# A hybrid attention and state-space layer: first-level scores from transposed key weights, values from token-major input, and the attention gates after the key scores

## The chip, the cores and the metric

The kernel runs on the 8 cores of one Trainium2 chip. The cores share no data: each computes 64 of the 512 positions (core c has positions c, c+8, c+16, ...) and reads all weights itself. The metric is the device time of the slowest core in microseconds.

## What is computed

```python
h = rms_norm(x, norm_mix_pre)                       # x: 512 x 2048, fp32
q, k, v, u, gate_a, gate_s = split(h @ w_in)        # q, k, v: 12 heads of 128; u: 1024
for g, (window, dilation) in enumerate(((128, 1), (512, 4), (2048, 16))):   # "levels"
    o[g], lse[g] = dilated_window_attention(q, k, v of heads 4g..4g+3, window, dilation)
attn = sum_g softmax(lse)[g] * o[g]                 # = one softmax over the keys of all levels
y = gelu(s5_ssm(u))                                 # 64 groups, 64 complex states each, scan over positions
ssm_branch = (y @ w_glu_v) * sigmoid(y @ w_glu_g)
merged = sigmoid(gate_a) * (attn @ w_attn_up) + sigmoid(gate_s) * ssm_branch
x = x + rms_norm(merged @ w_out, norm_mix_post)
h = rms_norm(x, norm_ffn_pre)                       # FFN width 5632
x = x + rms_norm((silu(h @ w_gate) * (h @ w_up)) @ w_down, norm_ffn_post)
```

The first level (dilation 1) looks at all 512 positions of a core's local order, the second at 128 of them, the third at the core's own 64.

## The kernel before

**Weights as pieces.** Every weight matrix is cut into pieces of 1 MB (128 partitions x 2048 fp32: four row tiles of 512 columns). A product with a core's own 64 positions takes one piece at a time (`own_piece`, L532 on): 4 matmuls, each with a 128x64 stationary tile of positions and 512 weight columns moving, even and odd ones in the two halves of the array (L566). Pieces that belong to the same 512 output columns form a chunk; behind each chunk come an eviction by ScalarE (`evict`) and a fold on TensorE (`fold_chunk`, L589) that adds the two halves and turns them. The chunks of the second level's keys and values (`C_K1`, `C_V1`) use 128x128 stationary tiles (L562).

**Heavy pieces.** What needs all 512 positions is a product of full width: u (8 pieces), the keys of level one (4) and its values (4). These 16 heavy pieces are split by ScalarE and VectorE into a high and a low part (`split_hi`, `split_lo`), as the input x is (`a_both`), and each quarter of a heavy piece costs 12 matmuls of 128x512 in three products (`heavy_quarter`, L528).

**Order.** A table, `OWN_IN_GROUP`, sets how many own pieces stand among the quarters of each of the 16 heavy pieces. `unit_order` makes one list of units from it, and every engine walks that list: TensorE computes a unit, ScalarE and VectorE split for later ones, and the hops (8 batches of the state-space tables: two sets of 4 transposes, L605, then 32 matmuls, L615) and the scan on VectorE stand at fixed units. After the last heavy piece the attention runs (`attention_scores`, softmax, `turn_probs`, `attention_out`), then the pieces of the GLU, of `w_attn_up`, `w_out` and the FFN: 228 pieces in all.

**Slots and queues.** SyncE issues all piece loads in order (L473), each behind a wait for its slot. While the heavy pieces run, own pieces have 4 slots and heavy ones 2; the other 11 (eight under `a_both`) come free at its end, so from there 17 pieces can be ahead. SyncE's queue also has the loads of u (`load_u`, L457), which is stored to memory and read back transposed; ScalarE's queue has only its stores (L821).

Of the kernel before, what the change touches and what calls it, by code (L numbers as in the profile page):

```python
# [28 lines left out]
P = 128  # L29
# [16 lines left out]
KEYS = SEQ + 2 * OWN + OWN  # L46
# [19 lines left out]
FRONT_CHUNKS = 15  # L66
M_GLU = 4 * FRONT_CHUNKS
M_UP = M_GLU + 16
M_OUT = M_UP + 4
M_FFN = M_OUT + 16  # L70
M_DOWN = M_FFN + 8 * FFC
PIECES = M_DOWN + 4 * FFC
C_K1, C_V1, C_Q, C_K2, C_V2 = 8, 9, 10, 13, 14
C_GLU, C_UP, C_OUT = 15, 23, 27
# [7 lines left out]
M_FREE = sum(OWN_IN_GROUP)  # L82

# [5 lines left out]
def unit_order():  # L89

    order, m = [], 0
    for h, n in enumerate(OWN_IN_GROUP):
        for half in range(2):
            order += [("q", h, 2 * half), ("q", h, 2 * half + 1)]
            more = n - n // 2 if half else n // 2
            order += own_units(m, more)
            m += more
    return order + own_units(M_FREE, PIECES - M_FREE)

# [4 lines left out]

SQUARES_AT = (AT["q", 0, 3], AT["q", 1, 1], AT["q", 1, 3], AT["q", 2, 1])
# [3 lines left out]
BATCH_EVERY = 5  # L109
FIRST_HOPS = (AT["q", 5, 0], AT["q", 8, 3])  # L110
U_LOAD_AFTER = [sum(OWN_IN_GROUP[:4 * c + 4]) + 4 for c in range(2)]
# [3 lines left out]
def hop_at(s):  # L115


    for half, first in enumerate(FIRST_HOPS):
        batch, part = divmod(s - first, BATCH_EVERY)
        if 0 <= batch < HALF and part < 3:  # L120
            return 3 * (HALF * half + batch) + part
    return None


def chunk_of(m):

    if m < M_GLU:
        return m // 4, m % 4, 4
    if m < M_UP:
        return C_GLU + (m - M_GLU) // 2, (m - M_GLU) % 2, 2  # L130
    if m < M_OUT:
        return C_UP + m - M_UP, 0, 1
    if m < M_FFN:
        return C_OUT + (m - M_OUT) // 4, (m - M_OUT) % 4, 4
    if m < M_DOWN:
        return C_FFN + (m - M_FFN) // 4, (m - M_FFN) % 4, 4
    return C_DOWN + (m - M_DOWN) // FFC, (m - M_DOWN) % FFC, FFC


C_WIDE = C_UP  # L140


def ended_at(s):

    if 0 <= s < len(UNITS) and UNITS[s][0] == "p":
        n, k, of = chunk_of(UNITS[s][1])
        return n if k == of - 1 else None
    return None


def last_piece(n):
    return [m for m in range(PIECES) if chunk_of(m)[0] == n][-1]

# [12 lines left out]
DIL_KB = 120  # L166
A_KB = tuple(range(0, 64, 8))
# [3 lines left out]
DIL_SLOT, K_SLOT = RAW_KB.index(DIL_KB), RAW_KB.index(KEY_KB)  # L171


def freed_by_heavy(slot):

    kb = RAW_KB[slot]
    if kb in A_KB:
        return HEAVY - 4 + kb // 16
    return HEAVY - 2 + HEAVY_RAW_KB.index(kb) if kb in HEAVY_RAW_KB else HEAVY - 1


def own_slots():

    free_at = []
    for slot in range(len(RAW_KB)):
        if slot < OWN_RAW:
            free_at.append(slot - 10)
        elif slot == DIL_SLOT:
            free_at.append(AT["p", M_GLU - 1])
        elif slot == K_SLOT:  # L190
            free_at.append(AT["p", M_FREE] + 5)
        else:
            free_at.append(AT["q", freed_by_heavy(slot), 3])
    prev = {}
    found = []
    for m in range(PIECES):
        slot = min(range(len(RAW_KB)), key=lambda s: free_at[s])
        found.append((slot, prev.get(slot, -1)))
        free_at[slot] = AT["p", m]
        prev[slot] = m  # L200
    return found
# [5 lines left out]
def load_order():  # L207

    order = [("h", 0), ("x", 0), ("x", 1), ("h", 1), ("x", 2), ("x", 3)]
    m = 0  # L210
    for h in range(2, HEAVY + 1):
        n = OWN_IN_GROUP[h - 1]
        ahead = min(n, 3)
        order += own_units(m, ahead) + ([("h", h)] if h < HEAVY else []) + own_units(m + ahead, n - ahead)
        m += n
    return order + own_units(M_FREE, PIECES - M_FREE)


LOADS = load_order()
# [11 lines left out]
def loads_into(load):  # L231

    return sum(1 for x in LOADS[:LOADS.index(load) + 1] if slot_of(x) == slot_of(load) and x not in TILEWISE)
# [19 lines left out]
SCAN_PARTS = (LAG - 1) + LAG // 2 + 4  # L253
SCAN_AT = tuple(first + BATCH_EVERY * (HALF - 1) + 3 for first in FIRST_HOPS)
assert SCAN_AT[1] + SCAN_PARTS <= OUTPUT_HOP


def scan_at(s):

    for half, first in enumerate(SCAN_AT):  # L260
        if first <= s < first + SCAN_PARTS:
            return half, s - first
    return None
# [5 lines left out]
def build(nc, A, out):  # L269
    ctx = ExitStack()  # L270
    with ctx:
# [19 lines left out]
        def arrived(load, k=0):  # L291
# [4 lines left out]
        k0_t = at_kb("k0_t", 128, [P, HEADS, SEQ])  # L296
        v0 = at_kb("v0", 136, [P, SEQ // P, HEADS * P])
# [6 lines left out]
        bl = [at_kb(f"bl{i}", kb, [P, BP, 2, LAG, CH]) for i, kb in enumerate((152, 191.5))]  # L304
# [4 lines left out]
        c_raw = at_kb("c_raw", 164, [P, 2, PAIRS, CH])  # L309
# [3 lines left out]
        p_t = [at_kb(f"p_t{i}", kb, [P, 6, P]) for i, kb in enumerate((172, 155))]  # L313
# [15 lines left out]
        slopes = at_kb("slopes", 205, [P, 2 * GROUPS])  # L329
# [6 lines left out]

        dist = at_kb("dist", 144, [P, KEYS])
        sc = [at_kb(f"sc{i}", kb, [P, KEYS]) for i, kb in enumerate((147, 152))]
# [33 lines left out]
        u_ev, u_kept, k0_ev, v0_ev = sem("u_ev"), sem("u_kept"), sem("k0_ev"), sem("v0_ev")  # L372
        u_stored = [sem(f"u_stored{t}") for t in range(4)]
        u_in = [sem(f"u_in{c}") for c in range(2)]
# [6 lines left out]
        scores, neg_max, exped, normed, probs_t, probs_c, heads, at_made = (  # L381
            sem(n) for n in ("scores", "neg_max", "exped", "normed", "probs_t", "probs_c", "heads", "at_made"))
# [25 lines left out]
        def _(sp):  # L408
# [14 lines left out]

            def slot_is_free(load):
                kind, i = load
                if kind == "h" and i > 1:
                    sp.wait_ge(heavy_done, 4 * (i - 1))
                if kind == "p":
                    slot, prev = RAW_SLOTS[i]
                    if prev >= 0:  # L430
                        sp.wait_ge(piece_done, prev + 1)
                    elif slot < OWN_RAW:
                        x_is_used(slot)
                    elif slot == K_SLOT:
                        sp.wait_ge(heads, 2)
                    elif slot == DIL_SLOT:
                        sp.wait_ge(piece_done, M_GLU)
                    else:
                        sp.wait_ge(heavy_done, 4 * freed_by_heavy(slot) + 4)

            def source(load):
                kind, i = load
                return A["x_t"][:, 2048 * i:2048 * i + 2048] if kind == "x" else A["wh" if kind == "h" else "w"][i]
# [4 lines left out]

            def load_u(c):

                for t in range(4):
                    sp.wait_ge(u_stored[t], 16 * (c + 1))
                if c:
                    sp.wait_ge(w_made, HALF)
                for lag in range(LAG):
                    col = OWN * CLASSES.index(LAG - 1 - lag)
                    sp.dma_start(u_all[CH * lag:CH * lag + CH, :, :],  # L457
                                 u_d[512 * c:512 * c + 512, col:col + OWN].rearrange("(g i) n -> i g n", i=CH)
                                 ).then_inc(u_in[c], 16)
# [6 lines left out]
            for load in LOADS[2:]:  # L466
# [7 lines left out]
                for c in range(2):  # L474
                    if load == ("p", U_LOAD_AFTER[c]):
                        load_u(c)
# [3 lines left out]
                if load == ("p", 12):  # L480
                    sp.dma_start(c_raw[:], A["ssm_c"]).then_inc(c_in, 16)
                if load == ("p", M_FREE - 3):
                    sp.wait_ge(y_made, 1)
                    sp.dma_start(dist[:], A["dist"]).then_inc(late_in, 16)
                if load == ("p", M_OUT + 6):
                    sp.wait_ge(heads, 2)
# [7 lines left out]
        def _(pe):  # L494
            def heavy_quarter(h, k):

                c, q = h // 4, h % 4
                if h:
                    pe.wait_ge(lo_ready, 4 * h + k + 1)
                    if c == 0:  # L500
                        pe.wait_ge(x_lo, 4 * q + k + 1)
                wh, wl = (w[:, :].rearrange("p (k n) -> p k n", n=512) for w in (heavy_high, heavy_low[h % 2]))
                xh, xl = a_both[:, 4 * q + k, 0, :], a_both[:, 4 * q + k, 1, :]
                first, last = q == 0 and k == 0, q == 3 and k == 3
                if h == 0:
                    pe.wait_ge(hi_ready, k + 1)
                    pe.wait_ge(x_hi, k + 1)
                    for t in range(4):
                        nc.tensor.matmul(ps[:, t, :], wh[:, k, P * t:P * t + P], xh, start=first, stop=False)  # L509
                    pe.wait_ge(x_lo, k + 1)  # L510
                    for t in range(4):
                        nc.tensor.matmul(ps[:, t, :], wh[:, k, P * t:P * t + P], xl, start=False, stop=False)
                    pe.wait_ge(lo_ready, k + 1)
                    for t in range(4):
                        mm = nc.tensor.matmul(ps[:, t, :], wl[:, k, P * t:P * t + P], xh, start=False, stop=False)
# [931 lines left out]
```

## Time and profile before

| | |
|---|---|
| median of 3 runs | 900.26 us (898.29 to 915.05) |
| the profiled execution | 897.15 us, its span on the slowest core (core 4) 895.6 us |
| TensorE busy | 760.2 us (85%), 3692 matmul records |
| VectorE, ScalarE, GpSimd busy | 198.1, 136.5, 91.6 us |
| memory traffic | 267.58 MB, mean 299 GB/s |

In the records an fp32 matmul stands twice, one in the split type once. In the windows view a row has the stretch, its length, then the busy time (and count) of matmuls, weight loads, VectorE, ScalarE and GpSimd, the granted clock of TensorE as a share of full speed, the DMA share and GB/s. Durations of single matmuls overlap; what a group costs is the distance between starts, or its entry in the chain of waits.

### The profile page before, as it was taken

The page shows a single profiled execution, that of the slowest core. Times are in us where ns is not written, and L with a number is a line of the kernel's source. Part 1 is how long each engine was busy: PE and PEld are TensorE (multiplying, and loading weights), DVE is VectorE, ACT ScalarE, POOL GpSimd, SP SyncE. Part 2 cuts the span into 40 slices and gives each one's busy share as a digit, 9 for nine tenths or more (in the row PEclk, how much of TensorE's full clock was granted, in tenths as well). Part 3 has the DMA queues.
Part 4 walks back from the last instruction along what each step waited for, and adds up shares of the span by engine and source line. Part 5 has one row for each costly group of instructions (what it writes and reads, how often), then busy time and mean ns, then how long its engine had stood idle before and what let it go on. Part 6 is the DMA issues. An engine that isn't in the chain of part 4 may idle for free.

```text
span 895.6 us, 10477 instructions; the slowest of 8 cores (882.2 to 895.6 us)
## 1 busy us (share of the span) xinstructions
PE 760.2 (85%) x3692; PEld 387.3 (43%) x3692; DVE 198.1 (22%) x458; ACT 136.5 (15%) x225; POOL 91.6 (10%) x104
## 2 busy tenths in 40 slices
PE   6999999998999968999999799777677776676674
PEld 5555656555565535665544333222222222222121
DVE  4444210188313883112011400000000000000001
ACT  6431111200112011213211111000000000000001
POOL 0058233500322000000000200000000000000000
PEclk9888888898999998999799799999999999999998
DMA  8967998587988995799999999999999999999993
GB/s 247 326 209 247 301 280 276 188 285 248 251 275 268 294 331 163 203 320 341 342 340 333 338 347 335 337 344 342 337 341 341 344 335 340 343 341 335 340 340 101
DMA packets 48818, 267.58 MB, mean 299 GB/s; under 512 B 13824, under 2 KB 14336, under 8 KB 17408
## 3 DMA queue, kind: packets, MB, share of 16 engines
q1 hardware_dynamic: 47616, 264.81, 90.8%
q10 hardware_dynamic: 1152, 2.10, 0.6%
q8 instruction: 32, 0.52, 0.2%
q14 instruction: 18, 0.15, 0.0%
HBM read 264.26 MB, written 2.62 MB: 298 GB/s over the span
## 4 chain that ended last, share of the span: by engine, by line
PE 52%; DMA 20%; SPq 19%; DVE 5%; issue 2%; ACT 1%; DVEq 0%; ACTq 0%
PE ps L566 20%; PE ps L528 18%; DMA raw<-w 18%; SPq L473 18%; PE ps L589 4%; PE ps L562 3%; DMA raw<-wh 2%; SPq L446 1%; PE ps L615 1%; PE ps L605 1%; DVE s_t L1145 1%; PE ps L695 1%; PE ps L685 1%; PE ps L509 1%; PE ps L625 1%
## 5 line engine op out<-in xcount | busy, mean ns | idle before, releaser
L566 PE MATMUL ps<-raw,h_st 128*64 128x512 f32 x704 | 169.5, 611 | 59.1 <-DMA raw<-w 53.1
L528 PE MATMUL ps<-a_both,heavy_high 128*128 128x512 f32 x352 | 122.1, 430 | 0.0
L566 PE MATMUL ps<-raw,f_st 128*64 128x512 f32 x352 | 85.8, 601 | 41.5 <-DMA raw<-w 41.2
L566 PEld LDWEIGHTS ps<-raw,h_st 128*64 128x64 f32 x704 | 50.6, 139 | 160.1 <-issue 159.3
L566 PE MATMUL ps<-raw,h_dil 128*64 128x512 f32 x416 | 106.4, 652 | 0.0
L528 PEld LDWEIGHTS ps<-a_both,heavy_high 128*128 128x128 f32 x352 | 70.8, 208 | 27.4 <-issue 14.6
L589 PEld LDWEIGHTS ps<-fold,ev 128*128 128x128 f32 x432 | 55.4, 199 | 44.6 <-issue 44.0
L931 DVE TENSOR_TENSOR heavy_low<-raw,heavy_high 128x512 fp32r<-128x512 f32 x64 | 46.5, 741 | 125.4 <-ACT heavy_high L750 123.5
L528 PE MATMUL ps<-a_both,heavy_low 128*128 128x512 f32 x176 | 73.6, 418 | 0.0
L566 PEld LDWEIGHTS ps<-raw,f_st 128*64 128x64 f32 x352 | 25.1, 136 | 96.8 <-issue 96.6
L589 PE MATMUL ps<-fold,ev 128*128 128x64 f32 x432 | 61.6, 288 | 6.0 <-ACT ev L780 6.0
L1016 DVE TENSOR_TENSOR f_st<-ps,act_t 128x256 f32<-128x256 f32 x11 | 4.7, 425 | 233.3 <-PE ps L589 233.3
L566 PEld LDWEIGHTS ps<-raw,h_dil 128*64 128x64 f32 x416 | 28.7, 146 | 54.7 <-issue 54.4
L528 PE MATMUL ps<-heavy_high,a_both 128*128 128x512 f32 x128 | 44.0, 411 | 8.3 <-DVE k_t L960 8.3
L750 ACT ACTIVATE heavy_high<-raw 128x512 fp32r<-128x512 f32 x64 | 38.4, 624 | 53.7 <-PE ps L528 28.5
L780 ACT ACTIVATE ev<-ps,rstd 128x512 f32<-128x512 f32 x22 | 15.1, 688 | 183.6 <-PE ps L566 182.2
L1336 POOL TENSOR_TENSOR og<-og,rs_n 128x320 f32<-128x320 f32 x1 | 1.2, 1237 | 387.5 <-DVE rs_n L1119 387.5
L528 PEld LDWEIGHTS ps<-a_both,heavy_low 128*128 128x128 f32 x176 | 36.5, 207 | 7.9
L780 ACT ACTIVATE ev<-ps 128x512 f32<-128x512 f32 x20 | 12.0, 600 | 182.5 <-PE ps L566 182.5
L1007 DVE TENSOR_TENSOR og<-ps,gains 128x256 f32<-128x256 f32 x8 | 3.4, 425 | 161.6 <-ACT sq L799 161.6
L528 PEld LDWEIGHTS ps<-heavy_high,a_both 128*128 128x128 f32 x128 | 24.9, 194 | 20.2 <-issue 14.8
L1308 POOL TENSOR_TENSOR bl<-ptmp 128x512 f32<-128x512 f32 x16 | 20.4, 1274 | 121.8 <-PE ps L605 120.2
(183 smaller groups left out, 602.1 us busy)
## 6 DMA issues: line engine op xcount, KB each, us to landing
raw<-w SPq DMA_DIRECT2D x227, 1024.0 KB, 28.6
raw<-wh SPq DMA_DIRECT2D x15, 1024.0 KB, 10.8
raw<-x_t SPq DMA_DIRECT2D x3, 1024.0 KB, 13.1
u_d<-u_st ACTq DMA_DIRECT2D x8, 256.0 KB, 10.6
u_all<-u_d SPq DMA_DIRECT2D x16, 128.0 KB, 7.4
raw<-wh SPq DMA_DIRECT2D x4, 256.0 KB, 7.3
raw<-x_t SPq DMA_DIRECT2D x4, 256.0 KB, 7.3
raw<-w SPq DMA_DIRECT2D x4, 256.0 KB, 26.3
```

Of the source, the lines that this page charges most:

```text
L446: sp.dma_start(raw[slot_of(load)][:, tile_cols(k)], source(load)[:, tile_cols(k)]).then_inc(tile_in[load][k], 16)
L473: sp.dma_start(raw[slot][:, :], source(load)).then_inc(raw_in[slot], 16)
L509: nc.tensor.matmul(ps[:, t, :], wh[:, k, P * t:P * t + P], xh, start=first, stop=False)
L528: mm = nc.tensor.matmul(ps[:, t, :], st, mv, start=first and i == 0, stop=last and i == 2)
L562: mm = nc.tensor.matmul(o, h_dil[:, 4 * j + k, :], w[:, k, :], start=first and k == 0, stop=last and k == 3)
L566: mm = nc.tensor.matmul(o[rows, :], own(4 * j + k), w[:, k, :], start=first and k < 2, stop=last and k >= 2)
L589: mm = nc.tensor.matmul(t_bank(n)[:, OWN * i:OWN * i + OWN], src[:, P * i:P * i + P], fold[:, :], start=True, stop=True)
L605: mm = nc.tensor.transpose(ps[:, 7, P * e:P * e + P], bl[b % 2][:, e, part, :, :].rearrange("p s c -> p (s c)"), ident[:, :])
L750: nc.scalar.activation(heavy_high[:, cols], raw[slot_of(("h", h))][:, cols], ACT.Copy).then_inc(hi_ready, 1)
L780: nc.scalar.activation(dst, ps[:, 4 + n % 2, :], ACT.Copy, scale=scale).then_inc(ev_done, 1)
L931: tt(heavy_low[h % 2][:, cols], raw[slot_of(("h", h))][:, cols], heavy_high[:, cols].bitcast(F32), ALU.subtract).then_inc(lo_ready, 1)
L1308: tt(bl[b % 2][:, :, ri, :, :], t0, t1, op).then_inc(bl_ready, 1)
```

## The change

**Level-one keys.** The heavy product for the keys is gone. With q of the four heads at hand, `key_states` multiplies the key weights, stored transposed (4 pieces, "key"), by q: 8 units g of 8 matmuls, 128x128 stationary, 64 columns moving, fp32. ScalarE and VectorE split the result (`state_high`, `state_low`), and `key_scores` multiplies it by the input kept in `a_both`: 8 units s of 12 matmuls with 256 or 384 columns moving. The queries are taken in two halves of 32, of which the first needs only 256 of the keys.

**Level-one values.** The heavy product for the values is gone too. `token_sums` multiplies the input in token-major order (a new input `x_tok`, 4 more loads of 1 MB, "token") by the probabilities (8 units x, each 2 x (256 + 3 x 128) columns, fp32), ScalarE copies the sums (16 copies of 128x256), and a chunk `C_VO` of 4 pieces multiplies them by the value weights, 16 matmuls of 128 columns each in place of 4 of 512.

**Order.** 8 heavy pieces remain, all of u, the last 4 cut differently (256 columns of two halves of the rows, with the same number of matmuls). `OWN_IN_GROUP` puts 44 own pieces among them. The chunks are reordered: the 16 pieces of the attention gates (`C_A`) stand behind the units g and s, and the scores of the other levels and the softmax beside them. The stream has 240 entries, 4 of them tokens.

**Slots and queues.** Up to the units g the own slots are the same 4; each unit s frees one slot under `a_both`. The loads of heavy pieces from the third on, of u and of `ssm_c` go from SyncE's queue to ScalarE's. u is stored and loaded in three parts, and the scan has three parts of 16, 8 and 8 pairs; the second and third stand at every unit from the second g on.

```diff
-HEAVY = 16
-OWN_IN_GROUP = (0, 2, 3, 6, 5, 5, 6, 6, 7, 7, 7, 6, 3, 3, 2, 2)
+HEAVY = 8
+OWN_IN_GROUP = (0, 2, 3, 6, 8, 8, 9, 8)
...
+    order += [("g", 0, 0), ("g", 0, 1)]
+    for i in range(8):
+        order += [("s", i // 2, i % 2)] + ([("g", (i + 2) // 2, i % 2)] if i < 6 else [])
+    order += own_units(M_KEY + 4, M_TOKEN - M_KEY - 4)
+    order += [("x", 0, 0), ("x", 0, 1)]
+    for j in range(4):
+        order += ([("x", j + 1, 0)] if j < 3 else []) + own_units(M["own", C_VO, j], 1)
+        order += [("x", j + 1, 1)] if j < 3 else []
+    return order + own_units(M_GLU, PIECES - M_GLU)
...
+            def key_states(j, i):
...
+                for a in range(2):
+                    o = ps[:, i, 256 * a:256 * a + 256].rearrange("p (x h n) -> p x h n", x=HALVES, h=HEADS)
+                    for head in range(HEADS):
+                        mm = nc.tensor.matmul(o[:, :, head, :], w[:, head, P * (2 * i + a):P * (2 * i + a) + P],
+                                              q_t[:, head, :], start=True, stop=True)
+                mm.then_inc(g_made, 1)
...
+            def key_scores(j, i):
+
+                pe.wait_ge(g_low, 2 * j + i + 1)
...
+                        for r, (st, mv) in enumerate(((hi, planes[0]), (hi, planes[1]), (lo, planes[0]))):
+                            mm = nc.tensor.matmul(ps[:, 2 + x, 0:KEY_COLS[x]], st, mv[:, blocks, :, :],
+                                                  start=kt == 0 and r == 0, stop=kt == KT - 1 and r == 2)
+                mm.then_inc(keys_done, 1)
...
+            def token_sums(j, i):
...
+                    nc.tensor.matmul(ps[:, i, at:at + 256], x[:, 1, cols], p0_t[:, 1:3, :], start=a == 0,
+                                     stop=False)
+                    nc.tensor.matmul(ps[:, i, at:at + P], x[:, 0, cols], p0_t[:, 0, :], start=False, stop=False)
...
+                    elif n == C_VO:
+                        for head in range(HEADS):
+                            cols = slice(P * head, P * head + P)
+                            mm = nc.tensor.matmul(o[rows, cols], px[:, j % 2, k, head, :], w[:, k, cols],
...
+            def load_u(c):
+
+                first, n = U_HEAVY[c]
+                for t in range(first % 4, first % 4 + n):
+                    act.wait_ge(u_stored[t], 16 * (c > 0) + 16)
...
+            def load_heavy(h):
+
+                slot = slot_of(("h", h))
+                act.dma_start(raw[slot][:, :], A["wh"][h]).then_inc(raw_in[slot], 16)
...
+            def state_high(j, i):
+                act.wait_ge(g_made, 2 * j + i + 1)
+                nc.scalar.activation(g_hi[:, i, :, :].rearrange("p a n -> p (a n)"), ps[:, i, :], ACT.Copy
+                                     ).then_inc(g_high, 1)
```

TensorE, before, where the heavy product of the level-one values begins (`heavy_high` and `heavy_low` are the split weights, `raw` a weight slot, `h_dil` the positions):

```order
L528 MATMUL ps<-a_both,heavy_low_62 128x512
L566 MATMUL ps<-raw_45,h_dil 64x512 x4
L566 MATMUL ps<-raw_46,h_dil 64x512 x4
L566 MATMUL ps<-raw_47,h_dil 64x512 x4
L528 MATMUL ps<-heavy_high,a_both 128x512
L528 MATMUL ps<-heavy_low_61,a_both 128x512
L528 MATMUL ps<-heavy_high,a_both 128x512 x2
L528 MATMUL ps<-heavy_low_61,a_both 128x512
L528 MATMUL ps<-heavy_high,a_both 128x512 x2
L528 MATMUL ps<-heavy_low_61,a_both 128x512
```

This goes on for 16 quarters, with own pieces between. TensorE, changed, behind the last heavy quarter (`q_t` is q, `g_hi` and `g_lo` are its split products):

```order
L614 MATMUL ps<-raw_44,h_dil 64x512 x4
L614 MATMUL ps<-raw_45,h_dil 64x512 x4
L614 MATMUL ps<-raw_46,h_dil 64x512 x4
L614 MATMUL ps<-raw_47,h_dil 64x512 x4
L632 MATMUL ps<-q_t,raw_44 128x2x32 x8
L683 MATMUL ps<-ev,fold 64x512
L632 MATMUL ps<-q_t,raw_44 128x2x32 x8
L648 MATMUL ps<-a_both,g_hi 128x256 x2
L648 MATMUL ps<-a_both,g_lo 128x256
L648 MATMUL ps<-a_both,g_hi 128x384 x2
```

Four own pieces stand behind the last heavy quarter, and then the units g and s alternate; nothing of full 512 columns in the split type follows.

ScalarE, before, around the first stores of u (`ev` is the eviction of a chunk, `sig` a gate, `gt` a table copy of a hop):

```order
L821 DMA u_d<-u_st 128x512 x4
L750 ACTIVATE heavy_high<-raw_48 128x512 x2
L780 ACTIVATE ev<-ps,rstd_c 128x512
L787 ACTIVATE sig_a<-ps 128x256
L750 ACTIVATE heavy_high<-raw_49 128x512 x3
L780 ACTIVATE ev<-ps,rstd_c 128x512
L750 ACTIVATE heavy_high<-raw_49 128x512
L814 ACTIVATE gt<-ps 128x4x128
L787 ACTIVATE sig_a<-ps 128x256
L814 ACTIVATE gt<-ps 128x4x128
```

ScalarE, changed, at the same place:

```order
L910 DMA u_d<-u_st 128x512 x4
L837 ACTIVATE heavy_high<-raw_48 128x512 x2
L934 DMA raw_49<-wh 128x2048
L867 ACTIVATE ev<-ps,rstd_c 128x512
L923 DMA u_all<-u_d 16x32x64 x8
L876 ACTIVATE sig_s<-ps 128x256
L903 ACTIVATE gt<-ps 128x4x128 x2
L837 ACTIVATE heavy_high<-raw_49 128x512 x2
L867 ACTIVATE ev<-ps,rstd_c 128x512
L876 ACTIVATE sig_s<-ps 128x256
L903 ACTIVATE gt<-ps 128x4x128 x2
```

The load of a heavy piece (`raw<-wh`) and the eight loads of `u_all` now stand in ScalarE's order, the latter between an eviction and the first table copies.

SyncE, changed, where the fourth key piece has been issued:

```order
L512 DMA raw_46<-w 128x2048
L512 DMA raw_47<-w 128x2048
L518 DMA dist<-dist 128x1024
L512 DMA raw_44<-w 128x2048
L512 DMA raw_50<-w 128x2048
L512 DMA raw_51<-w 128x2048
L512 DMA raw_45<-w 128x2048
L512 DMA raw_52<-w 128x2048
L512 DMA raw_53<-w 128x2048
```

Behind `dist` follow the gate pieces, the first of them into slots under `a_both` (50 to 57) as the units s free them, others into the four own slots (44 to 47).

## Rows read from the trace of the kernel before

**Rows 1.** Spans of the cores and TensorE's granted clock (cores view).

```profile
core 2: 882.2 us, clock 0.971
...
core 4: 895.6 us, clock 0.941
```

**Rows 2.** Core 4 by stretches: length, busy per engine, clock, DMA share, GB/s (windows view).

```profile
0.00:93.30 93.30, 85.16 (x331) 51.74 (x331) 42.15 (x80) 38.18 (x55) 35.41 (x60) 0.85 0.82 259
93.30:179.20 85.90, 85.90 (x460) 52.77 (x462) 11.04 (x16) 15.54 (x29) 29.70 (x26) 0.81 0.87 260
179.20:201.60 22.40, 22.40 (x102) 12.57 (x98) 19.76 (x49) 2.11 (x4) 0.63 (x1) 1.00 0.90 285
201.60:303.00 101.40, 98.53 (x502) 58.41 (x500) 46.56 (x129) 16.10 (x29) 18.69 (x15) 0.97 0.91 265
303.00:403.20 100.20, 90.60 (x522) 57.03 (x522) 43.10 (x118) 17.77 (x28) 0.00 (x0) 0.97 0.82 259
403.20:873.60 470.40, 368.16 (x1742) 150.96 (x1740) 31.09 (x64) 44.28 (x78) 4.92 (x2) 0.97 1.00 340
```

**Rows 3.** Bytes moved (page, section 2).

```profile
DMA packets 48818, 267.58 MB, mean 299 GB/s; under 512 B 13824, under 2 KB 14336, under 8 KB 17408
```

**Rows 4.** Chain of waits, 84 to 150 us, at clock 0.81: start, us, what.

```profile
93.27 6.52 PE ps L528 x24
99.79 4.36 PE ps L566 x16
104.15 1.23 PE ps L589 x8
...
121.58 0.52 PE ps L605 x4
...
129.12 1.07 PE ps L615 x32
```

**Rows 5.** Chain of waits of the whole execution, at clock 1.00; last transfer at the end.

```profile
234.52 3.44 PE ps L562 x8
...
249.97 2.75 PE ps L528 x12
...
357.16 3.58 PE ps L566 x16
...
855.30 25.95 DMA raw<-w
```

**Rows 6.** Timeline of TensorE, 188 to 192 us, clock 1.00: a fold of 4 matmuls.

```profile
189.53 1.10 PE L589 MATMUL ps<-fold,ev 128*128 128x64 f32 x8
190.56 1.94 PE L566 MATMUL ps<-raw,h_dil 128*64 128x512 f32 x8
```

**Rows 7.** Transfers issued from 93 to 180 us: KB each, median us to landing.

```profile
raw<-w SPq DMA_DIRECT2D x16, 1024.0 KB, 8.6
raw<-wh SPq DMA_DIRECT2D x3, 1024.0 KB, 9.9
```

**Rows 8.** Weight pieces issued from 93 to 180 us, issue to landing (line view, L473).

```profile
DMA to landing us min/median/max: 4.8/9.4/17.2
```

**Rows 9.** Timeline of SyncE, 84 to 125 us: the issues of u_all.

```profile
103.13 12.34 SPq L457 DMA_DIRECT2D u_all<-u_d  x8
```

**Rows 10.** Groups by line and shape, to 420 us: busy, mean ns, idle before.

```profile
L931 DVE TENSOR_TENSOR heavy_low<-raw,heavy_high 128x512 fp32r<-128x512 f32 x64 | 46.5, 741 | 125.4 <-ACT heavy_high L750 123.5 <-DVE s_t L1145 1.4 <-DVE s_t L1161 0.4
...
L1140 DVE TENSOR_TENSOR scan_t<-lam,s_t 128x256 f32<-128x256 f32 x14 | 9.0, 642 | 1.0 <-DVE s_t L1037 0.3
...
L1141 DVE TENSOR_TENSOR scan_t<-lam,s_t 128x128 f32<-128x128 f32 x14 | 5.9, 419 | 0.0
```

More of the change, by code:

```diff
@@ L63 @@
 ROUND = 12582912.0
[L66 to L74, printed above, removed]
+C_S, C_Q, C_K2, C_K1, C_V1, C_V2, C_A, C_VO = 0, 4, 7, 8, 9, 10, 11, 15
+C_GLU, C_UP, C_OUT = 16, 24, 28
 C_FFN = C_OUT + 4
@@ L77, with pieces_of, stream @@
 CHUNKS = C_DOWN + 4
-HEAVY = 16
-OWN_IN_GROUP = (0, 2, 3, 6, 5, 5, 6, 6, 7, 7, 7, 6, 3, 3, 2, 2)
-M_FREE = sum(OWN_IN_GROUP)
+C_WIDE = C_UP
+C_KEYS = C_A
+def pieces_of(n):
+    return 2 if C_GLU <= n < C_UP else 1 if C_UP <= n < C_OUT else FFC if n >= C_DOWN else 4
+def stream():
+    order = [("own", n, j) for n in range(C_KEYS) for j in range(4)]
+    order += [("key", j) for j in range(4)]
+    order += [("own", n, j) for n in range(C_KEYS, C_VO) for j in range(4)]
+    for j in range(4):
+        order += [("token", j), ("own", C_VO, j)]
+    return order + [("own", n, j) for n in range(C_GLU, CHUNKS) for j in range(pieces_of(n))]
+STREAM = stream()
+PIECES = len(STREAM)
+M = {piece: m for m, piece in enumerate(STREAM)}
+M_KEY, M_TOKEN, M_GLU = M["key", 0], M["token", 0], M["own", C_GLU, 0]
+M_OUT, M_FFN, M_DOWN = (M["own", c, 0] for c in (C_OUT, C_FFN, C_DOWN))
+U_HEAVY = ((0, 4), (4, 2), (6, 2))
+HEAVY = 8
+OWN_IN_GROUP = (0, 2, 3, 6, 8, 8, 9, 8)
+assert sum(OWN_IN_GROUP) == M_KEY
 def own_units(first, n):
@@ L204 @@
 RAW_SLOTS = own_slots()
[L207 to L219, printed above, removed]
+LOADS = [("h", 0), ("x", 0), ("x", 1), ("h", 1), ("x", 2), ("x", 3)] + own_units(0, PIECES)
 TILEWISE = (("h", 0), ("x", 0), ("p", PIECES - 1))
@@ L231, in loads_into @@
 def loads_into(load):
-    return sum(1 for x in LOADS[:LOADS.index(load) + 1] if slot_of(x) == slot_of(load) and x not in TILEWISE)
+    kind, i = load
+    if kind == "h":
+        return i // 2 + (i % 2)
+    heavies = sum(1 for h in range(1, HEAVY) if OWN_RAW + h % 2 == slot_of(load))
+    return heavies + sum(1 for x in LOADS[:LOADS.index(load) + 1]
+                         if x[0] != "h" and slot_of(x) == slot_of(load) and x not in TILEWISE)
 def split_step(h, k):
@@ L505, in heavy_quarter @@
[L505 to L515, printed above, removed]
+                if 0 < h < 4:
+                    pe.wait_ge(x_lo, 4 * h + k + 1)
@@ new lines, in token_sums @@
+            def token_sums(j, i):
+                act.wait_ge(px_made, 2 * j + i + 1)
+                if j >= 2:
+                    act.wait_ge(piece_done, own_up_to(M["own", C_VO, j - 2]))
+                for a in range(2):
+                    k = 2 * i + a
+                    kt = 4 * j + k
+                    ins = nc.scalar.activation(
+                        px[:, j % 2, k, :, :].rearrange("p h (x n) -> p x h n", x=HALVES),
+                        ps[:, i, 256 * a:256 * a + 256].rearrange("p (x h n) -> p x h n", x=HALVES, h=HEADS),
+                        ACT.Copy, scale=gains[:, 0, kt:kt + 1])
+                ins.then_inc(px_ev, 1)
```

644 lines of the change are left out of this document (370 added, 274 removed).

## The prediction

> **What bounds the kernel now.** I read the cores first: core 4 is the slowest, with a mean granted clock of 0.941; core 2, at 0.971, ends 13 us earlier [rows 1]. Then the stretches of core 4 [rows 2]. From 403.2 us the DMA share is 1.00 at 340 GB/s, while TensorE is busy 368 of 470 us: this part is bound by bytes. Before it, DMA runs at 259 to 285 GB/s and TensorE is busy nearly all the time: this part is bound by TensorE. The chain of waits agrees: 93 to 150 us is matmuls end to end [rows 4], the end is a weight transfer [rows 5]. The granted clock is 0.81 until about 179 us, then near 1.00 with short dips [rows 2]. So the time is that at which TensorE stops holding loads back, plus the remaining bytes at 340 GB/s, plus a tail.
>
> I set this against the run itself. By 403.2 us the stretches moved 24.2 + 22.3 + 6.4 + 26.9 + 26.0 = 105.7 MB [rows 2]. Of 267.58 MB [rows 3] remain 161.9, at 340 GB/s 476.1 us; 403.2 + 476.1 = 879.3, so the tail is 16.3 us (outputs and the last norm).
>
> **Prices**, at clock 0.81 and 1.00. A heavy quarter of 12: 3.26 (6.52 for 24) and 2.75. An own piece: 2.18 and 1.79. A fold: 1.23 and 1.03 (start to start). A set of 4 transposes 0.52, the hop's last step 1.07, so a batch 2.1, at full clock 1.75. A piece with 128x128 stationary tiles: 3.44 at full clock [rows 4, 5, 6].
>
> **Removed.** 32 heavy quarters: 88 us at full clock. 8 heavy loads of 1 MB.
>
> **Added before the bytes take over.** Up to 93.3 us both programs hold the same TensorE work (groups of 0, 2, 3, 6 own pieces), so heavy piece 4 starts there. From there I add up TensorE:
> - Piece 4: 4 quarters 13.0, 8 own 17.4, 2 folds 2.5, 1 1/2 batches 3.2: 36.1, to 129.4 us.
> - Piece 5: 13.0 + 17.4 + 2.5 + 2 1/2 batches 5.3: 38.2, to 167.6.
> - Piece 6 at full clock: 11.0, 5 own 9.0, 4 pieces of C_K1 13.8, folds 2.1, 2 batches 3.5: 39.4. The 11.6 us until 179.2 do 9.4 of it; the rest ends at 209.2.
> - Piece 7: 11.0 + 4 of C_V1 13.8 + 4 own 7.2 + a fold's transposes 0.4 = 32.4, to 241.6.
>
> To this I add 4 us of stalls, bounded by 0 and 12.3. SyncE needed 12.34 us to issue the eight u_all loads [rows 9]; in the change ScalarE issues them, and behind them in its order wait a table copy that TensorE needs for the next set of transposes, and the splits of piece 5. TensorE has some 8 us of other work before that copy, so 2 to 4 us come through. The later parts are half as large. TensorE reaches the key products at T = 245.6 us.
>
> The own loads still have 4 slots. A slot's round is the landing plus a piece: 8.6 + 2.2 = 10.8 us [rows 7], or 2.7 us a piece, and the groups need one in 4.5 (piece 5: 38.2 over 8, plus a heavy load). At the longest landing, 17.2 us [rows 8], it is 4.9 a piece: about the pace of TensorE. So no stall in the sum, and this is the first place to look for one. The Trainium skill (DMA: Bandwidth & Descriptors, on issuing engines) says that transfers issued by different engines run on the same 16 DMA engines and interleave. By that rule a heavy load from ScalarE's queue delays the own ones in flight by its own time. That is still inside the 17.2 us, and the sum would stay.
>
> **Bytes left at T.** Landed by then: 4 x, 8 heavy, 44 own pieces, about 1.4 key pieces, 57.4 x 1.0486 = 60.2 MB; three quarters of u's 4.2 MB and a last store, 3.7; ssm_b and the rest 1.1: 65.0. The total is 267.58 + 4 pieces (252 loads against 248) + 0.16 for the larger dist = 271.9. Left: 206.9 MB, 608.5 us. The 4 pieces alone are 12.3 us, which the gain has to pay.
>
> **What the bytes hide.** Key stage, TensorE: 8 units g at twice a fold, 16.5 us; 8 units s between 13.8 (by columns: 320 of 512) and 22 (as a heavy quarter), I take 14; hops 3.5; together 34 to 42. VectorE: 8 splits at 0.74; 13 scan parts of 8 pairs, of which a part of 16 pairs costs up to 2.7 (19.8 us busy for seven and two splits), halved or not, 18 to 35, I take 27 since 128 elements cost 0.42 against 0.64 for 256 [rows 2, 10]. With copies, 34 us, and a wait of some 4 at the end: 39 us. During it SyncE has 3 key pieces, 12 gate pieces, dist, c_raw and u's last part to move, 16 MB or 47 us. So DMA is full, if it starts without a gap; I allow 2 us. Gates: 16 x 1.79 + 4 folds + scores and turns 4 + a wait for the softmax 2 = 39. Token sums: 1280 columns a unit at 0.86 us for 512, 2.15 x 8 = 17; C_VO 4 pieces between 1.8 and 3.4, 9; the state-space output 4: 30. From T to the GLU 108 us, in which DMA moves 36.7 MB, 33 pieces after the small loads. It is then at piece 78, TensorE at 72, and about 15 slots can be ahead: some 25 us of delay in these stages cost nothing, and a faster TensorE gains nothing. Beyond that cover each us late costs one.
>
> **Sum.** 245.6 + 2 + 608.5 + 16.3 = 872.4 us of span, against 895.6. With the 1.6 us around the span 874.0, against 897.15 in the same execution; the median shown is 0.35% above that one, so 877 us, 2.6% faster.
>
> **Rivals.**
> - *The clock stays low.* Rows 2 show 0.81 until 179 us and 1.00 after, with the same heavy matmuls on both sides, so the load alone does not hold it there. If it stayed through pieces 6 and 7, the 62.4 us after 179.2 would take 77.0: 892 us, within 2%. The Trainium skill (TensorE: Matmul & The Clock Gate, Part 1) has the rule for it: with three cores of a die in dense matmuls the die runs at 13/16 as long as the load lasts. The trace agrees with the level, 0.81, and not with "as long". Chance 0.13.
> - *The clock is not low at all on the slowest core.* Core 2 had that and gained 13 us, not the 30 us of TensorE's time, because loads then limit. 855 to 864 us. Chance 0.08.
> - *The ring of four slots starves (slower).* One mechanism: 33 own pieces from 93.3 us on, each at a quarter of (landing + 2.2). At landings of 17 to 20 us T becomes 253 to 276 and the time 885 to 908: within 2%, chance 0.12. Slower than by 2% needs T beyond 287, 5.9 us a piece, a landing of 21 us or more against 8.6 in the median and 17.2 at most: chance 0.06, about 925 us. For it speaks that u's store and load, 2 MB, fall into piece 4, which loads 9 MB in 36 us, 290 GB/s and more; in this stretch the kernel before got 260.
> - *The attention or the scan ends late.* The cover of 25 us would have to be used up, by scan parts ahead of the splits of g and ahead of the softmax in VectorE's order. 10 us past it give 887. Chance 0.05.
>
> The forecast has 0.56; its own range is 866 to 887, from stalls of 0 to 12 us and a rate of 338 to 342 GB/s.
>
> **Chances.** A measurement of this kernel tells about 2% from no change: 882 and 918 us. Faster: the forecast but for its upper part, 0.48, and the fast clock, 0.08: 0.56. Slower 0.06. The same: the rest, 0.38. The range leaves out 0.06 for the starved ring, and about 0.05 below and 0.08 above: 860 to 896.
>
> **What the profile of the changed kernel would show.** The 1.00 share of DMA beginning near 246 us, not 400. Heavy matmuls end, and key products begin, at 242 to 250 us on the slowest core; if later with TensorE idle before own pieces and a transfer as releaser, the ring starves; if later with TensorE busy at 0.81, it is the clock. A gap of TensorE at the table copies of the first batch shows ScalarE's issues. TensorE idle at the softmax or at the last splits of g with DMA full is the cover at work. A DMA share under 0.95 between 250 and 400 us would make the sum wrong, as would a rate other than 340 GB/s.

## The result, and the profile after

| | before | changed |
|---|---|---|
| median of 4 runs | 899.68 us | 912.67 us (912.04 to 916.42) |
| ratio | | 1.0169, 95% interval 1.0149 to 1.019 |
| profiled execution | 897.15 us, span 895.6 us (core 4) | 912.4 us, span 910.9 us (core 2) |
| TensorE, VectorE, ScalarE busy | 760.2, 198.1, 136.5 us | 750.8, 190.2, 126.9 us |
| memory traffic | 267.58 MB | 271.94 MB |

The kernel became 1.7% slower, where 877 us in a range of 860 to 896 was forecast. In some executions the cores of one die show a lower granted clock than the others and the time is longer: medians and ranges below are of all executions, ratios and their intervals leave these out. The cores view of the changed kernel, as [rows 1] of before:

```profile
core 2: 910.9 us, clock 0.899
core 5: 910.6 us, clock 0.928
```

Two cores end together at quite different mean clocks, so the mean clock alone did not set this time. The windows view of core 2, as [rows 2], cut where the forecast put the ends of heavy pieces 4, 5 and 6 (129.4, 167.6, 209.2) and T (245.6), the time at which TensorE reaches the key products:

```profile
0.00:93.30 93.30, 82.97 (x320) 51.56 (x322) 41.57 (x79) 37.10 (x53) 32.13 (x57) 0.84 0.78 250
93.30:129.40 36.10, 25.35 (x95) 13.66 (x92) 3.14 (x3) 2.71 (x5) 8.94 (x8) 0.74 1.00 272
129.40:167.60 38.20, 38.20 (x232) 21.25 (x231) 4.99 (x8) 6.71 (x12) 17.49 (x15) 0.77 0.65 203
167.60:209.20 41.60, 38.59 (x201) 23.15 (x203) 20.39 (x46) 4.76 (x8) 8.36 (x7) 0.94 0.80 267
209.20:245.60 36.40, 30.67 (x155) 18.40 (x152) 13.50 (x53) 5.73 (x10) 11.57 (x10) 0.91 0.56 180
245.60:272.10 26.50, 24.45 (x84) 11.69 (x83) 11.53 (x33) 1.38 (x2) 0.00 (x0) 1.00 0.71 235
272.10:320.00 47.90, 36.82 (x286) 34.75 (x287) 27.98 (x109) 6.85 (x12) 0.00 (x0) 0.82 0.75 265
320.00:403.20 83.20, 76.38 (x441) 48.41 (x441) 35.06 (x133) 15.63 (x34) 6.02 (x5) 0.81 0.96 328
403.20:873.60 470.40, 376.92 (x1871) 153.71 (x1869) 27.72 (x55) 43.55 (x74) 4.92 (x2) 0.95 0.99 339
```

TensorE was to run nearly without gaps up to T. It is idle 10.75 of the 36.1 us from 93.3 on and 21.5 us in the five stretches up to 272.1, where T now is; the line view of the key products has it:

```profile
L632 PE MATMUL ps<-q_t,raw x128: 219/275/472, 272.1 to 318.1; 128*128 128x64 f32 x128
```

So 26.5 of the 38.5 us by which the span misses 872.4 arise ahead of T. The other 12 arise behind it: DMA, which was to be full from T on, moves 265 GB/s in the next 47.9 us and 328 in the next 83.2. Against 340 these are 10.6 and 2.9 us lost, where 2 were allowed. The last 470 us run at 339. The DMA share between 250 and 320 us is 0.71 to 0.75, under the 0.95 that the forecast named as the sign that its sum is wrong.

The idle stretches of TensorE ahead of T, from its timeline (the bracket is the idle time before the row, and what ended it):

```profile
112.57 2.77 PE L614 MATMUL ps<-raw,h_dil 128*64 128x512 f32 x8 [1.99 <-DMA raw<-w]
...
128.78 1.09 PE L709 MATMUL ps<-ident,bl 128*128 128x128 f32 x4 [8.76 <-ACT gt L903]
...
200.26 1.94 PE L614 MATMUL ps<-raw,h_dil 128*64 128x512 f32 x8 [2.30 <-DMA raw<-w]
...
220.05 1.98 PE L719 MATMUL ps<-u_all,gt 128*64 128x64 f32 x32 [4.08 <-DMA u_all<-u_d]
```

With a second wait for `gt` of 1.64 us and two more for weights of 0.71 and 2.06 they make the 21.5: 10.4 for table copies of ScalarE, 4.1 for u itself, 7.1 for weight pieces. Why the copy was late stands in ScalarE's timeline, which answers to [rows 9]:

```profile
105.39 22.26 ACTq L923 DMA_DIRECT2D u_all<-u_d  x8
127.76 0.38 ACT L876 ACTIVATE sig_s<-ps 128x256 f32<-128x256 f32 x1 [21.91 <-issue]
128.04 0.59 ACT L903 ACTIVATE gt<-ps 128x512 f32<-128x512 f32 x1
```

The eight issues that took SyncE 12.34 us take ScalarE 22.26, and a gate and the table copy stand behind them. The chain of waits of the changed kernel shows how uneven they are, and what came of the second and third part of u:

```profile
107.67 12.06 ACTq L923
...
119.76 2.64 ACTq L923
...
122.43 4.03 ACTq L923
...
195.91 7.96 ACTq L923
203.90 6.25 ACTq L923
210.18 9.74 DMA u_all<-u_d
...
264.99 6.77 DMA raw<-w
...
279.36 0.33 ACTq L923
...
286.64 20.02 DMA u_all<-u_d
306.80 1.99 PE ps L719 x32
```

One issue takes 12.06 us, two of the second part 14.2 together, and the last transfer of the third part is 20 us on its way; TensorE stands 9.20 us for it. Each unit s behind it frees a slot, so SyncE has nothing to load meanwhile: it issues no load from 297.7 to 312.3. The third part also starts late, at 279.36, since ScalarE's order has it behind a unit g; its last store was issued at 264.6. That is the hole in DMA behind T (windows view):

```profile
300.00:320.00 20.00, 13.20 (x132) 12.95 (x133) 8.60 (x40) 2.28 (x4) 0.00 (x0) 0.74 0.46 173
```

The transfers themselves became later too. From issue to landing, least, median and most, of all loads of `u_all` before:

```profile
DMA to landing us min/median/max: 5.5/7.4/11.3
```

and in the changed kernel:

```profile
L923 ACTq DMA_DIRECT2D u_all<-u_d x24: 325/730/12065, 105.4 to 286.6; - x24
...
DMA to landing us min/median/max: 4.0/13.9/21.1
```

### The profile page after: what moved, and what is told of

Same layout as the page of the kernel before. It is cut to its first block, busy times and chain, and to the rows that moved or that the text cites. A ratio compares the mean times of both kernels' runs of the same rounds, so it can differ in the third digit from the quotient of the medians.

```text
span 910.9 us, 10671 instructions; the slowest of 8 cores (897.9 to 910.9 us)
## 1 busy us (share of the span) xinstructions
PE 750.8 (82%) x3769; PEld 384.9 (42%) x3769; DVE 190.2 (21%) x522; ACT 126.9 (14%) x214; POOL 91.6 (10%) x104
## 2 busy tenths in 40 slices
DMA packets 49523, 271.94 MB, mean 299 GB/s; under 512 B 14016, under 2 KB 14528, under 8 KB 17600
## 4 chain that ended last, share of the span: by engine, by line
PE 46%; DMA 22%; SPq 19%; ACTq 5%; DVE 4%; issue 2%; ACT 1%; DVEq 0%
PE ps L614 23%; SPq L512 18%; DMA raw<-w 15%; ACTq L923 5%; PE ps L567 5%; PE ps L690 4%; DMA u_all<-u_d 3%; PE ps L554 3%; PE ps L605 3%; DMA raw<-wh 2%; DMA raw<-x_t 1%; PE ps L610 1%; PE ps L719 1%; PE ps L664 1%; PE ps L786 1%
## 5 line engine op out<-in xcount | busy, mean ns | idle before, releaser
L614 PE MATMUL ps<-raw,h_dil 128*64 128x512 f32 x416 | 111.7, 684 | 5.0 <-DMA raw<-w 5.0
L690 PEld LDWEIGHTS ps<-fold,ev 128*128 128x128 f32 x440 | 58.6, 207 | 51.6 <-issue 51.1
L690 PE MATMUL ps<-fold,ev 128*128 128x64 f32 x440 | 66.4, 297 | 5.8 <-ACT ev L867 5.8
L567 PE MATMUL ps<-a_both,heavy_high 128*128 128x512 f32 x128 | 45.6, 440 | 0.0
L1071 DVE TENSOR_TENSOR heavy_low<-raw,heavy_high 128x512 fp32r<-128x512 f32 x32 | 26.4, 846 | 85.3 <-ACT heavy_high L837 85.0
L614 PE MATMUL ps<-raw,y_st 128*64 128x512 f32 x128 | 37.9, 732 | 0.0
L554 PE MATMUL ps<-a_both,heavy_high 128*128 128x512 f32 x96 | 35.7, 458 | 2.2 <-DVE heavy_low L1071 2.2
L614 PE MATMUL ps<-raw,m_st 128*64 128x512 f32 x128 | 32.0, 646 | 0.0
L567 PEld LDWEIGHTS ps<-a_both,heavy_high 128*128 128x128 f32 x128 | 26.3, 213 | 9.1 <-issue 4.1
L605 PE MATMUL ps<-raw,h_dil 128*128 128x512 f32 x64 | 29.9, 619 | 0.0
L567 PE MATMUL ps<-a_both,heavy_low 128*128 128x512 f32 x64 | 27.2, 425 | 0.0
## 6 DMA issues: line engine op xcount, KB each, us to landing
raw<-x_tok SPq DMA_DIRECT2D x4, 1024.0 KB, 12.3
```

Source lines behind the costliest of these rows:

```text
L554: mm = nc.tensor.matmul(ps[:, t, :], st[:, cols[t]], mv, start=False, stop=last and i == 2)
L567: mm = nc.tensor.matmul(ps[:, bank + t, :], st[:, cols], mv, start=kt == 0 and i == 0, stop=kt == KT - 1 and i == 2)
L605: mm = nc.tensor.matmul(o, h_dil[:, 4 * j + k, :], w[:, k, :], start=first and k == 0, stop=last and k == 3)
L614: mm = nc.tensor.matmul(o[rows, :], own(4 * j + k), w[:, k, :], start=first and k < 2, stop=last and k >= 2)
L690: mm = nc.tensor.matmul(o, src[:, P * i:P * i + P], fold[:, :], start=True, stop=n != C_VO)
L1071: tt(heavy_low[h % 2][:, cols], raw[slot_of(("h", h))][:, cols], heavy_high[:, cols].bitcast(F32), ALU.subtract).then_inc(lo_ready, 1)
```

## The experiments

The theory after this reading: not the new arithmetic or order costs the time, but the two groups of loads that moved to ScalarE's queue, u above all. Ratios are to the kernel before on the same chip, with their 95% intervals; where before has 894, the changed kernel's 1.0169 stands for about 909 us. The changed kernel itself ran only on the chip of the result, four times, so every comparison with it goes by its ratio.

**1. Only u back on SyncE.**

```diff
+                for c, m in enumerate((15, 31, M_KEY + 3)):
+                    if load == ("p", m):
+                        load_u(c)
...
-                    if s == U_LOAD_AT[c]:
-                        load_u(c)
```

The first `load_u` issues on SyncE, the removed one on ScalarE.

> The changed kernel with one part undone: the loads of u_all are issued by SyncE again (behind the own pieces 15 and 31 and the last key piece), not by ScalarE. Theory A: the changed kernel lost its gain because ScalarE stands 22 us and 15 us at these issues, with table copies and splits behind them, and because the small packets of u_all, on a queue of their own, land late (20 us at the third load). Then this one lands near the forecast, 870 to 888 us. Theory B: the four slots for own pieces starve whatever issues u: TensorE idles before own pieces, 900 us or more. Theory C: the new work (key products, scan, softmax) is what costs: 895 to 912 us, with the losses after 245 us.

Measured: 883.61 us against 893.65, ratio 0.9891 (0.9789 to 0.9993). By the ratios about 25 us are gone, with an interval of some 9 us to either side, and the kernel that was slower than before is no longer so. The first part is issued at the same time as before the edit, from 106.1 against 105.4 us. On its slowest core T is 252.8, span less T 625.0. Its chain (core 5) still waits for u, but TensorE stands 4.65 us and not 8.76:

```profile
109.61 5.88 SPq L511
...
117.92 7.59 DMA u_all<-u_d
```

**2. Only the heavy loads back on SyncE**, each behind three own pieces of its group:

```diff
-LOADS = [("h", 0), ("x", 0), ("x", 1), ("h", 1), ("x", 2), ("x", 3)] + own_units(0, PIECES)
+LOADS = load_order()
...
+                if kind == "h" and i > 1:
+                    sp.wait_ge(heavy_done, 4 * (i - 1))
...
-                    if k == 3 and h < HEAVY - 1:
-                        load_heavy(h + 1)
```

> The changed kernel with only the heavy loads put back on SyncE's queue; u_all stays on ScalarE's. Theory A (it is the u loads): 900 to 912 us, little changed. If the heavy transfers on ScalarE's queue are what holds the small packets up, the u_all issues shorten from 22 us to about 12 and the time falls to 885 to 900. Theory B: below 890, since own and heavy pieces then arrive in order.

Measured: 907.15 us, ratio 1.01 (1.0037 to 1.0163). Some 6 us better than the changed kernel's ratio, with intervals that overlap, so this gain is not shown; the loss against before stays. The long issue is there unchanged, so it doesn't come from heavy loads ahead of it on the same queue (chain, core 6):

```profile
99.72 11.21 ACTq L937
```

**3. Both back on SyncE** (the two edits together), run on three chips.

> The changed kernel with both the heavy loads and the u_all loads on SyncE's queue, as in the kernel before; only ssm_c stays with ScalarE. Theory A: 868 to 886 us, the forecast's range. Theory B and C: 895 us or more.

Measured: 876.81 us against 893.65.

> The changed kernel with heavy and u_all loads on SyncE's queue, once more, as the kernel against which the next three are read: 868 to 880 us, 1.5 to 2.6% faster than before.

Measured: 882.9 us against 894.82.

> Heavy and u_all loads on SyncE's queue, once more beside the next kernel: 870 to 884 us.

Measured: 880.07 us against 894.26, ratio 0.9828 (0.9718 to 0.9938). By this ratio everything else in the change is worth 1.7% of gain (0.6 to 2.8%), and the queues took 3.4% away. The windows of its core 6 (first run):

```profile
93.30:129.40 36.10, 27.94 (x147) 14.23 (x148) 1.98 (x3) 4.97 (x9) 12.88 (x12) 0.89 1.03 263
...
245.60:285.00 39.40, 37.30 (x290) 34.89 (x289) 28.39 (x109) 6.96 (x12) 0.00 (x0) 0.85 1.01 317
```

Behind T, 244.3 us here, DMA is full at once, as forecast, though at 317 GB/s at first. Ahead of it 8 us of the first stretch are still idle, 7.6 of them for weight pieces and 0.5 for u, and 13.7 us in all up to T (chain):

```profile
101.62 0.33 SPq L525
...
113.28 13.96 DMA raw<-w
...
164.39 14.88 DMA raw<-w
```

The longest of these waits, 5.26 us, ends at 105.00, on a piece that was issued before SyncE stood for the stores of u (until 101.62). Behind the eight issues SyncE gets to weight pieces again at 111.28; the one that leaves at 113.28 costs TensorE 1.90 us, that of 164.39 2.95. That is the ring of four slots running dry, at landings of 14 and 15 us. It isn't so in every execution: on the slowest core of the third run (core 5) weight pieces cost 2.8 us ahead of T and u 2.5.

**4. The kernel before with only its 16 loads of u on ScalarE.** The opposite side: the one suspect, without anything else of the change.

```diff
-                for c in range(2):
-                    if load == ("p", U_LOAD_AFTER[c]):
-                        load_u(c)
...
+                for c in range(2):
+                    if s == AT["p", U_LOAD_AFTER[c] - 4] + 1:
+                        load_u(c)
```

The removed call issues on SyncE, the added one on ScalarE.

> The kernel before with one part of the change alone: its 16 u_all loads are issued by ScalarE at the same places. Theory A: the issues block ScalarE for 15 to 25 us each time, TensorE waits for splits and table copies, and the kernel becomes 15 to 40 us slower, 915 to 940 us. If the queue does not matter (theories B and C): 898 to 903 us.

Measured: 919.2 us against 893.65, ratio 1.0146 (1.0031 to 1.0262). The 919.2 lies between two executions at 904.07 and 905.86 us and two at 932.55 and 933.84, and only the first two count for the ratio. So the suspect alone makes the kernel before slower, by 13 us (3 to 23): the sign is as expected, the size rather below the 15 to 40 us that were. Its chain has the same issues, and its landings went from 7.4 to 14.3 us in the median:

```profile
103.06 11.52 ACTq L816
...
115.22 12.05 ACTq L816
...
127.31 4.25 ACTq L816
```

Behind them stands the split of a heavy piece, for which TensorE waits (timeline, core 7):

```profile
134.04 1.19 PE L513 MATMUL ps<-a_both,heavy_high 128*128 128x512 f32 x2 [17.89 <-DVE heavy_low L931]
```

**5. The changed kernel with u issued by GpSimd**, a third queue, which leaves ScalarE free but not the transfers among SyncE's.

```diff
             for b in range(BATCHES):
+                if b in (2, 6):
+                    load_u(b // 4)
                 table(b)
+            load_u(2)
```

> The changed kernel with the u_all loads issued by GpSimd, at the matching places of its program, and the heavy loads still on ScalarE's queue. This tells the two halves of theory A apart. If ScalarE's blocked order is what costs, it is free here, and TensorE reaches the key products near 246 us or a little later: 875 to 890 us. If what costs is that u's small packets on a queue of their own take turns with the 1 MB loads and land late, the loads still land after 14 us or more and the kernel stays at 895 to 912 us.

Measured: 891.68 us, ratio 0.9974 (0.9928 to 1.0021), between the changed kernel and number 1. An issue now takes 0.56 us in the median, and TensorE no longer waits for a table copy ahead of T, but a load still lands late (chain, core 5):

```profile
103.14 4.54 POOL u_all L1467 x7
107.68 19.74 DMA u_all<-u_d
...
179.77 19.29 DMA raw<-w
```

Against the changed kernel's ratio, taking u out of ScalarE's order is worth about 17 us (1.0169 to 0.9974, intervals apart). This includes the third load, issued from 259.2 us here and not from 279.4: on the slowest core T is 263.7 and not 272.1, and the span less T 626.6 and not 638.8. What a queue of its own for u costs beyond that is not settled: 7 us by the ratios (0.9974 to 0.9891), but the intervals overlap. The trace shows the landings, 10.3 us in the median, and 3.24 us of TensorE waiting for u.

**6. The changed kernel with only the third load of u on SyncE.** The 12 us behind T apart from the rest.

```diff
                 if load == ("p", M_KEY + 3):
+                    load_u(2)
...
-                    if s == U_LOAD_AT[c]:
+                    if c < 2 and s == U_LOAD_AT[c]:
```

> The changed kernel with only the third of its three u_all loads put back on SyncE's queue. In the changed kernel the span is 639 us longer than the start of the key products, against 625 with all of them on SyncE's. If the third load, for which TensorE waited 20 us in the key stage, is all of that difference, then the span is 624 to 628 us behind that start, the start stays at 256 to 272 us, and the time is 892 to 902 us.

Measured: 896.09 us, ratio 1.0072 (1.0021 to 1.0123), about 9 us off the changed kernel's. The span less T is 628.7 and 632.7 us on its two slowest cores (2 and 3, 889.7 us both), against 638.8. The edit moves the load in two ways, to the other queue and to an earlier place: it begins 6 us behind the issue of the last store (257.1 and 251.2) instead of 15. Which of the two gives how much was not separated. DMA behind T on its core 3, one of the slowest:

```profile
280.00:300.00 20.00, 14.09 (x152) 13.48 (x152) 15.79 (x67) 2.88 (x5) 0.00 (x0) 0.88 1.00 340
300.00:320.00 20.00, 16.75 (x98) 8.08 (x96) 16.23 (x58) 5.16 (x8) 6.29 (x5) 0.79 1.00 332
```

The hole at 300 to 320 us is closed (share 0.46 then 1.00).

**7. Is the rest bound by bytes?** The kernel of number 3, with a quarter of each token piece loaded, which the sums then read four times.

```diff
+                    cols = slice(0, 512) if load[0] == "p" and STREAM[load[1]][0] == "token" else slice(0, 2048)
-                    sp.dma_start(raw[slot][:, :], source(load)).then_inc(raw_in[slot], 16)
+                    sp.dma_start(raw[slot][:, cols], source(load)[:, cols]).then_inc(raw_in[slot], 16)
```

> The same kernel with three quarters of the token loads left out (3 of 4 MB; the token sums then read one tile four times, so the output is not the reference's). If the time after the key products is set by bytes, as the forecast has it, 3.1 MB less take 9.2 us off at 340 GB/s: 860 to 872 us. If TensorE or the softmax sets it there, no change: 868 to 880.

Measured: 878.0 us against 882.9 of the whole kernel on that chip; its ratio to before is 0.9894 (0.9745 to 1.0044). The sign is as expected, the difference lies inside the scatter, and the size is half of 3.1 MB at 340 GB/s. So this run does not settle the question; what speaks for bytes is the DMA share of 1.00. DMA stays full here too, at a lower rate on core 2, where the short rows fall:

```profile
320.00:360.00 40.00, 40.00 (x309) 29.80 (x309) 8.73 (x29) 8.20 (x19) 0.00 (x0) 1.00 1.00 320
```

against 344 GB/s in the same stretch of number 3 (core 6), which on this core would give back 2.8 of the 9 us. Core 3 of the same run has 349.

**8. Is there cover for VectorE?** Number 3 with 12 of the 13 steps of the scan's second and third part left out.

```diff
+                if c and i:
+                    if c == 2 and i == scan_parts(c) - 1:
+                        dve.sem_inc(scanned, 1)
+                    return
```

> The same kernel with all but the first of the 13 steps of the second and of the third scan part left out (some 30 us of VectorE's work beside the key products and the softmax; the output is not the reference's). If the cover of some 25 us holds, the time stays within 3 us of the uncut kernel. If the key stage and the softmax behind these scan steps set the time (theory C), it falls by 5 us or more.

Measured: 882.38 us, ratio 0.9856 (0.9804 to 0.9908), against 882.9 us of the whole kernel on that chip. The 0.5 us are inside the 3 us expected for a scan that is covered: VectorE's scan is hidden.

**9. Two attempts on what is left of number 3.** The issues of u spread, two behind each of four own pieces:

```diff
+                for c, m in enumerate((15, 31)):
+                    for i in range(4):
+                        if load == ("p", m + i):
+                            load_u(c, range(2 * i, 2 * i + 2))
```

> The same kernel with the eight u_all loads of the first and second part issued two by two behind four own pieces each, and the first four batches of hops moved two to four units later to match. With both on SyncE's queue TensorE still waited 14 and 15 us for own pieces whose loads stood behind the eight issues. If that is what is left of the ring's starvation, 860 to 872 us, 5 to 10 us less than the kernel it is made from. If the small packets themselves take the DMA engines' time, no change: 868 to 880.

Measured: 887.53 us against 882.9, ratio to before 0.9927 (0.9862 to 0.9993): not better; the 4.6 us more lie inside the scatter of the kernel that it is made from (868.94 to 893.4). And own pieces moved ahead, so that the ring is less pressed where u is stored:

```diff
-OWN_IN_GROUP = (0, 2, 3, 6, 8, 8, 9, 8)
+OWN_IN_GROUP = (0, 2, 3, 9, 6, 8, 8, 8)
```

> The kernel before this one with the own pieces shifted forward: 9, 6, 8, 8, 8 of them beside heavy pieces 3 to 7 in place of 6, 8, 8, 9, 8, hops moved to match. With u on SyncE's queue the stretch of heavy piece 4 has a DMA share of 1.03 and TensorE waits there, while the stretch before has 0.84. If DMA time in piece 4 is what is left of the loss, TensorE reaches the key products 3 to 8 us earlier: 864 to 878 us. If not, no change.

Measured: 885.97 us against 880.07, ratio 0.991 (0.9847 to 0.9973). Also refuted; the waits for weight pieces only moved (behind transfers of 7.56 us at 111.58 and 15.53 us at 176.74 in its chain TensorE waits 1.63 and 3.64 us). The best kernel is number 3, by the ratios 1.7% faster than before and 3.4% faster than the change as it was made.

## Why the prediction was wrong

- **What bounds the kernel** (TensorE up to T, bytes behind it): right. The steps behind T add to 626.8 us. Where u's third load is on SyncE, the slowest core has 625.0 (number 1), 625.4, 628.6 and 625.0 (the three runs of 3), 628.7 and 632.7 (6). In the changed kernel it is 638.8. The bytes moved by T, 65.0 MB in the forecast, are 64.8 by the windows above, though at 272.1 us.
- **TensorE's work up to T**: nearly right. With both groups on SyncE T was 244.3, 253.2 and 249.6 us on the slowest cores of the three runs, against 245.6. That is partly luck: there was less work at 0.81 in the first (its clock is 0.97 from 129.4 to 167.6 us), and there were waits for weights, 13.2, 4.0 and 2.8 us, that the sum had at nothing. In the changed kernel TensorE was busy 157.3 us from 93.3 to T against 148.3 in the sum; of the 9, 2.9 are old work (piece 4 begins at 96.15), the rest, as far as can be seen, slower clock around the pauses: the 12 heavy matmuls behind the longest take 5.00 us, not 3.26.
- **"4 us of stalls, bounded by 0 and 12.3"**: this step failed. It took the duration of eight issues from SyncE's row and carried it to another queue. There they took 22.26 us, and 8.76 came through to TensorE where 2 to 4 were said. The "later parts half as large" brought 1.64 and 4.08 us ahead of T, and 9.20 behind it. With 7.1 us for weights the pauses are 21.5 us, 17.5 more than the term. With the 9 of the point above that is the 26.5. The upper end, 12.3, was no bound at all: it was a number of the queue that was being left.
- **The price of a landing**: not in the sum. The prediction weighed only what heavy loads do to others, not that u's own transfers, of rows of 256 bytes, would share with full weight pieces on another queue. They landed at 13.9 us in the median instead of 7.4. The Trainium skill (DMA: Bandwidth & Descriptors, "Queues, rings and completion order") says that each DMA engine takes turns between queues by packets of some 9 to 17 descriptors. By that rule a turn of u moves little and then waits for a turn of whole 8 KB rows. The direction of numbers 1, 4 and 5 agrees (landings 6.7, 14.3, 10.3 us); the turns themselves no run here showed. The rule that was used, that transfers of different issuers only interleave, is of the same page, and the conclusion "the sum would stay" was drawn for the heavy loads alone, for which number 2 has some 6 us with intervals that overlap.
- **"I allow 2 us"** for DMA's start behind T: failed by 12, by the third load, which on ScalarE started late and was 20 us on its way; number 6 takes some 9 of it back. **The cover of 25 us** for VectorE's work held (number 8), but it was no cover for a wait that stops the units s, since these free the slots of the loads.
- **Rivals.** The starved ring was real and not the main cause: 7.1 us in the changed kernel, 13.2, 4.0 and 2.8 in the three runs of number 3, which is nevertheless faster. The clock came out as the forecast had it, 0.81 until about 180 us; that the clock stayed low was no part of it. No rival had the mechanism that decided, a blocked ScalarE, as a case for slower, though the forecast named its sign: "a gap of TensorE at the table copies of the first batch", 8.76 us. The 1.7% lie inside the 2% that the prediction called the same, chance 0.38, but above the range: for this it had left 0.08 and, for the starved ring, 0.06.

What stays open is why one issue holds ScalarE's queue for 11 to 12 us (in the changed kernel and in numbers 2 and 4 alike), where SyncE's longest was 3.9 before and 5.9 in number 1, and GpSimd's 0.8. That a queue may not take more until its packets had their turns would fit ScalarE's, but was only argued, and GpSimd's short issues on a queue of its own don't speak for it. Open too is how to keep the ring filled around u's store and load, and how the loss behind T divides between the third load's place and its queue; both attempts on the ring failed.

## What to carry to other kernels

Price a DMA that moves to another engine by what it does on that engine's queue, not by the row of the old one: the issue stands in the new engine's order, with all that this order has ahead of it and behind it. Here many short rows on a queue of their own, beside one that streams large rows, landed late from both other engines, and ScalarE was held by their issue. Put such loads on the queue that carries the stream, behind a piece whose consumer is far away, and leave an engine that TensorE waits for without them. And where slots are freed by units that wait for something, a cover counted in microseconds of transfers is no cover for that wait, as the transfers stop with it.

## What the runs showed of the hardware

- The same loads, issued by SyncE, ScalarE and GpSimd, took up to 5.9, 12.1 and 0.8 us each to issue, and landed at 6.7, 13.9 and 10.3 us in the median (numbers 1, the changed kernel, 5).
- A second spell at 0.81. In the changed kernel the clock was 1.00 from 180 us on, but for dips around the pauses of TensorE, and fell again at about 324, on six of eight cores, until 484 to 496 (core 2):

```profile
360.00:400.00 40.00, 40.00 (x256) 30.18 (x253) 2.60 (x6) 8.01 (x18) 0.00 (x0) 0.81 1.00 346
...
440.00:480.00 40.00, 40.00 (x177) 17.41 (x174) 4.67 (x11) 6.52 (x12) 0.00 (x0) 0.81 1.00 344
```

  DMA was full meanwhile. Core 5 had no such spell (0.94 and 0.98 in the stretches 320 to 400 and 400 to 480) and needed 640.6 us from its T, 270.0, to its end; core 2 needed 638.8. So it cost nothing that can be seen. What starts and ends it was not tried. The rule of the Trainium skill (TensorE: Matmul & The Clock Gate, Part 1) takes a die to 13/16 of the clock once three of its cores run dense matmuls, and holds it there while the load lasts. The trace agrees with the level, 0.81. It doesn't agree with the second half: from 172 to 180 us core 2 has 0.81, from 180 to 188 1.00, with the matmuls of the heavy stage running without a gap on both sides.
- A full DMA share is no fixed rate: with a share of 1.00 from 320 to 360 us core 2 of number 7 moved 320 GB/s, core 3 of the same run 349, and core 6 of number 3 344. Whether the rows of 2 KB in number 7 make the difference is not shown.
